# Attention maxima fused with the mask pass, convolutions spread over the attention phase, and an earlier first copy of a gate group

### What does this kernel compute?

```python
def sink_softmax(s, mask, sinks):
    s = jnp.where(mask, s, -jnp.inf)
    sk = sinks[:, :, None, None]
    m = jnp.maximum(jnp.max(s, axis=-1, keepdims=True), sk)
    p = jnp.exp(s - m)
    return p / (jnp.sum(p, axis=-1, keepdims=True) + jnp.exp(sk - m))

def rglru_branch(xr, conv_prev, h_prev, pos, w_conv, b_conv, w_a, b_a, w_i, b_i, lam):
    xp = jnp.concatenate([conv_prev.astype(xr.dtype), xr], axis=1)
    xc = b_conv
    for j in range(CONV_W):
        xc = xc + xp[:, j:j + l] * w_conv[j]
    xb = xc.reshape(b, l, REC_BLOCKS, REC_BW)
    gate_a = jnp.einsum('blnc,ncd->blnd', xb, w_a).reshape(b, l, REC_W) + b_a
    gate_x = jnp.einsum('blnc,ncd->blnd', xb, w_i).reshape(b, l, REC_W) + b_i
    r = jax.nn.sigmoid(gate_a)
    i = jax.nn.sigmoid(gate_x)
    ...
```

### What does the change do?

Four edits. In `maxima` the two mask passes and the reduction that followed them become one `tensor_tensor_reduce` per head, which scales, adds the mask and leaves the maximum. In `weights` the multiplications per head become one `tensor_tensor` over the unit with a broadcast factor. The convolutions 1 to 9 run at steps 2, 4, 6, 8, 10, 12, 14, 16 and 17; before, convolutions 1 to 8 ran at steps 3 to 18, and the ninth in the gate phase. ScalarE copies out the first bank of a gate group after the group's first half-height products (`edges_mm`); before, it waited for the group's whole first chunk.

```diff
-CONV_AT = (3, 6, 9, 11, 13, 15, 17, 18)
+CONV_AT = (2, 4, 6, 8, 10, 12, 14, 16, 17)
...
-                    act.wait_ge(pe_chunk, c + 1)
+                    if j % 2:
+                        act.wait_ge(pe_chunk, c + 1)
...
                     for i in ((3, 4) if part else (0, 1, 2)):
                         t = 5 * half + i
+                        if i == 0:
+                            act.wait_ge(edges_mm, N_G // 2 * l + j // 2 + 1)
+                        if i == 1:
+                            act.wait_ge(pe_chunk, c + 1)
                         nc.scalar.activation(dst[:, t, :], ps[2 + i][:, 0:C], ACT.Sigmoid,
...
-                    per = n * w // 2
-                    for g in range(2):
-                        ins = v.scalar_tensor_tensor(
-                            out=sp[q][:, g * per:(g + 1) * per], in0=ps[2 + 2 * q + g][:, 0:per], scalar=HD ** -0.5,
-                            in1=mask[:, 0:per], op0=ALU.mult, op1=ALU.add)
+                    each = n // 2
+                    for i in range(n):
+                        bank = ps[2 + 2 * q + i // each]
+                        a = w * (i % each)
+                        ins = v.tensor_tensor_reduce(sp[q][:, i * w:(i + 1) * w], bank[:, a:a + w], mask[:, 0:w], HD ** -0.5, -3e38,
+                                                     ALU.add, ALU.max, mx[q][:, i:i + 1])
                     step(ins)
-                    step(v.tensor_reduce(mx[q][:, 0:n], sp[q][:, 0:n * w].rearrange("p (i w) -> p i w", i=n), AX, ALU.max))
...
-                    for i in range(n):
-                        ins = v.tensor_scalar(sp[q][:, i * w:(i + 1) * w], sp[q][:, i * w:(i + 1) * w], rinv[q][:, i:i + 1], None, ALU.mult)
+                    rows = sp[q][:, 0:n * w].rearrange("p (i w) -> p i w", i=n)
+                    ins = v.tensor_tensor(rows, rows, rinv[q][:, 0:n].unsqueeze(2).to_broadcast([P, n, w]), ALU.mult)
                     ins.then_inc(p_norm, 1)
...
                 for j in range(N_G):
                     hi_lo(c0 + C_G + j + 2)
-                    if j == 1:
-                        conv(9)
```

### What did one profiled run look like?

One profiled execution on the slowest core, in us unless ns is written; L12 is line 12 of the kernel. 1 busy time (PEld: TensorE's weight loads), 2 busy tenths in 40 slices (PEclk: granted clock), 3 DMA queues, 4 the chain that ended last, 5 costly groups with the idle time before them and its releaser, 6 DMA issues.

```text
span 1357.2 us, 23976 instructions
## 1 busy us (share of the span) xinstructions
PE 1339.0 (99%) x8383; PEld 1238.5 (91%) x8383; DVE 1077.4 (79%) x1641; ACT 806.5 (59%) x1215; POOL 138.6 (10%) x137
## 2 busy tenths in 40 slices
PE   9999999999999999999999999999999999999997
PEld 9999989999999999999989899997888888888886
DVE  6778999876666664456699999758999999999987
ACT  5456677435333333343566684357888888888885
POOL 3200002002000000001000030021012012022010
PEclk9999999999999999999999999999999999999999
DMA  7533354445444444444423445498999999999991
GB/s 256 167 118 96 108 170 140 146 140 178 146 146 139 141 146 146 141 140 145 155 94 110 156 143 158 156 371 322 408 396 396 396 387 375 396 386 371 405 342 62
DMA packets 83546, 298.32 MB, mean 220 GB/s; under 512 B 9600, under 2 KB 11136, under 8 KB 83456
## 3 DMA queue, kind: packets, MB, share of 16 engines
q1 hardware_dynamic: 77904, 278.26, 57.7%
q0 software_dynamic: 5408, 18.72, 4.7%
q10 hardware_dynamic: 144, 0.14, 0.0%
HBM read 285.50 MB, written 11.58 MB: 219 GB/s over the span
## 4 chain that ended last, share of the span: by engine, by line
PE 83%; DVE 13%; ACT 2%; issue 1%; DMA 1%; SPq 0%; DVEq 0%; ACTq 0%
PE ps L1498 16%; PE ps L1500 16%; PE ps L1499 16%; PE ps L1823 10%; PE ps L1827 10%; PE ps L1824 10%; DVE wlo L942 4%; DVE xc L1082 2%; DVE whi L948 1%; DVE mx L1105 1%; DVE sp L1101 1%; PE ps L1859 1%; DVE xcl L1087 1%; PE ps L1661 1%; PE ps L1814 0%
## 5 line engine op out<-in xcount | busy, mean ns | idle before, releaser
L942 DVE TENSOR_TENSOR wlo<-raw,whi 128x1024 fp32r<-128x1024 f32 x230 | 284.1, 1237 | 122.3 <-ACT whi L555 114.0
L1021 DVE TENSOR_TENSOR mwlo<-mraw,mwhi 128x1024 fp32r<-128x1024 f32 x290 | 343.9, 1222 | 30.0 <-ACT mwhi L555 25.2
L555 ACT ACTIVATE mwhi<-mraw 128x1024 fp32r<-128x1024 f32 x290 | 304.4, 1062 | 59.7 <-PE ps L1827 55.3
L555 ACT ACTIVATE whi<-raw 128x1024 fp32r<-128x1024 f32 (+1 forms) x208 | 216.9, 1046 | 193.9 <-DMA raw<-w_mix 120.1
L1498 PE MATMUL ps<-xuh,whi 128*128 128x336 f32 x576 | 183.4, 318 | 0.8 <-DVE xul L953 0.8
L1499 PE MATMUL ps<-xul,whi 128*128 128x336 f32 x576 | 181.5, 315 | 0.0
L1500 PE MATMUL ps<-xuh,wlo 128*128 128x336 f32 x576 | 181.2, 315 | 0.0
L1498 PE MATMUL ps<-xnh,whi 128*128 128x336 f32 (+1 forms) x544 | 174.4, 321 | 2.9 <-DVE wlo L942 2.8
L1500 PE MATMUL ps<-xnh,wlo 128*128 128x336 f32 (+1 forms) x544 | 170.7, 314 | 0.0
L1499 PE MATMUL ps<-xnl,whi 128*128 128x336 f32 (+1 forms) x544 | 170.7, 314 | 0.0
L1823 PE MATMUL ps<-mwhi,xeh 128*128 128x512 f32 x384 | 152.7, 398 | 0.3 <-ACT xeh L555 0.3
(11 more groups left out here) (327 smaller groups left out, 2580.8 us busy)
## 6 DMA issues: line engine op xcount, KB each, us to landing
mraw<-w_moe SPq DMA_DIRECT2D x292, 512.0 KB, 8.2
raw<-w_mix SPq DMA_DIRECT2D x159, 512.0 KB, 3.5
raw<-w_ffn SPq DMA_DIRECT2D x72, 512.0 KB, 3.5
tok_d<-xt POOLq DMA_DIRECT2D x6, 224.0 KB, 4.7
ysum_d<-zero POOLq DMA_DIRECT2D x3, 448.0 KB, 10.1
ysum<-ysum_d POOLq DMA_DIRECT2D x3, 448.0 KB, 11.3
o_y<-nt SPq DMA_DIRECT2D x8, 168.0 KB, 1.9
kc<-kc_in POOLq DMA_DIRECT2D x2, 512.0 KB, 6.3
```

Of the source, the lines that this page charges most:

```text
L555: return nc.scalar.activation(out, in_, ACT.Copy)
L942: v.tensor_tensor(wlo[c % RING][:, :, :], raw[c % RING][:, :].rearrange("p (k n) -> p k n", n=P), f32(whi[c % RING][:, :, :]), ALU.subtrac ...
L1021: v.tensor_tensor(mwlo[q % MRING][:, :, :], mraw[q % MRING][:, :].rearrange("p (k n) -> p k n", n=512), f32(mwhi[q % MSPLIT][:, :, :]), AL ...
```

### How fast was the old version?

| | before |
|---|---|
| median of 3 runs | 1359.35 us (1359.0 to 1360.27) |
| profiled execution, its own time | 1359.04 us |
| its span, first to last instruction | 1357.2 us |
| TensorE (PE) busy | 1339.0 us, 99% |
| VectorE (DVE) busy | 1077.4 us, 79% |
| ScalarE (ACT) busy | 806.5 us, 59% |
| mean granted TensorE clock | 0.998 |

### What was predicted before the run?

TensorE was taken to bound the kernel; its waits of 5.0 us for low weight parts and 1.0 us for gate copies, less about 1 us that stays, gave some 5 us: 1354.4 us, between 1352.0 and 1358.3 us.

### Did it help?

About level: a run takes 0.48% less time than it did.

| | before | after |
|---|---|---|
| median | 1359.35 us (5 runs, 1359.0 to 1361.54) | 1353.43 us (5 runs, 1352.55 to 1355.36) |
| ratio after to before | | 0.9952, 95% interval 0.9941 to 0.9963 |
| profiled execution and its span | 1359.04 and 1357.2 us | 1352.55 and 1350.7 us |
| VectorE busy | 1077.4 us | 1060.1 us |
| mean granted TensorE clock | 0.998 | 0.998 |

What follows compares the result with a forecast made beforehand.

Steps and rivals of the forecast that it cites:

- only waiting time could be won: Attention and gate phases: TensorE's work stays, so only its waits can go, 5.0 us for low weight parts, 1.0 us for gate copies.
- VectorE's relief: VectorE in each layer: 17 units bring some 6 to 9 us less work, more than its lag near 1.5 us.
- the fused pass: Maxima on VectorE: mask pass stays, maximum made on the way, two-head pieces priced as before; separate reduction of about 0.69 us goes.
- four short pieces: Maxima on VectorE: four pieces of 128 columns cost perhaps 0.1 to 0.2 us more than two of 256.
- The softmax weights: Weights on VectorE: about even; four short multiplications as one pass slightly cheaper, two as one slightly dearer.
- The move of the convolutions: Gate phase: the ninth convolution ahead of the gates takes about 3 us from the queue before the low part 1.43 us late.
- The gate copies: Gate phases: nearly all of TensorE's 1.0 us wait for the sigmoid copies of the gate banks goes.
- The way to a slower kernel: Attention: fused operation over twice a plain pass, VectorE behind with convolutions every second step, waits double: 1364 us; slower given 0.10.

### Why the prediction held, and which of its terms were off

The main cause of the 5.9 us is that the maxima and the mask pass became one operation on VectorE. VectorE splits the weights for TensorE in the same queue, and that queue was too long; about 10 us of it went in each layer. With the softmax edits alone the kernel gained 2.9 us (1359.4 to 1356.5 us; 3.4 us of the 6.1 us in the profiled stretch from the first attention phase to the first gather of the experts), and with all of the change but them it was 2.8 us slower than before (1362.18 us), because the move of the convolutions pays only behind them. The two softmax edits were not run apart; by the distances in VectorE's timeline the maxima bring 10.1 us per layer and the softmax weights 0.3 us.

**That only waiting time could be won, and about how much, was right.** TensorE's work is the same, and its waits for the low weight parts fell from 5.0 to 1.5 us and for the gate copies from 1.0 us to nothing. Forecast were some 5 us and 1354.4 us; measured were 5.9 us and 1353.43 us. That the sum came so close is in part luck, as two of its terms below acted in another way than was said. The waits themselves fell by 4.5 us; the one that was measured from start to start cost somewhat more than its row says. Before, a group of four transposes starts at 701.79 us that the next chunk follows after 0.35 us where it does not wait; with a wait of 0.92 us in its row it followed after 1.52 us, so 1.17 us were lost.

**VectorE's relief was sized well in its pieces and a little low in its sum.** The prediction took 6 to 9 us per layer, pricing the fused pass like the plain one and four short pieces 0.1 to 0.2 us above two long ones. Both held: 256 columns took 420 ns fused and 419 ns plain, and a unit of four pieces took 0.97 us where one of two took 0.80 us. VectorE's busy time fell by 17.3 us (1077.4 to 1060.1 us), 8.7 us per layer, inside what was said. What counts for its queue is the time from start to start: 4 units of four heads saved 0.54 us each, 8 units of two heads 0.71 us and 5 small ones 0.46 us, which makes 10.1 us per layer. The prediction's own terms give 7.5 to 7.9 us for the 12 large units (12 reductions of 0.69 us, less 4 times 0.1 to 0.2 us) and another 2.2 us for the reductions of the 5 small units (about 440 ns each), so its 6 to 9 us was low for them. The softmax weights came out about even, as forecast: 0.79 to 0.61 us for four heads and 0.53 to 0.61 us for two. From start to start the old multiplication grew by about 0.53 ns per column (0.198 us for 128, 0.265 us for 256), the new one by 1.04 ns (0.36 us for 272, 0.61 us for 512).

**The move of the convolutions was taken for a gain by itself, and that step was wrong.** The prediction said that taking the ninth convolution out of the gate phase removes 3 us from the queue ahead of the low part that came 1.43 us late. The 3 us have to go somewhere: with the convolutions moved alone, that wait went, but the attention phases grew from 103.24 to 104.77 us and from 101.49 to 105.09 us, and the kernel took 1362.59 us, 3.2 us more than before. With a convolution in every second step VectorE needed 11.1 us for two steps of the second layer and TensorE 10.2 us. Only after the softmax edits had taken about 0.5 to 0.7 us from each unit did the move fit. Then it was needed: without it, and with the rest of the change, a wait of 1.06 us stood in the second layer's gate phase, since VectorE was at that convolution from 754.94 to 758.17 us, just ahead of the split that TensorE wanted; that kernel took 1355.35 us. With the convolution moved as well, VectorE waited 3.22 us for the data of that chunk, and TensorE's wait was 0.20 us.

**The gate copies were over-sized where they act, and worked further on.** The prediction let their 1.0 us go in full. The waits did go, but TensorE then met the next one, the low part of a chunk that arrives by DMA in a ring of four buffers. With the rest of the change in place the earlier copy shortened the two gate phases by only 0.4 us in all. Behind them it brought another 0.5 us in the first layer and 0.7 us in the second: ScalarE is done with the gates earlier, so VectorE's product of `ig` and `xc`, which waits for the last copy, starts 1.8 to 2.1 us behind the first chunk of the `yr` projection instead of 2.4 to 2.7 us, and the low parts of the chunks behind it come earlier. The times of the kernels with and without the earlier copy differ by 1.5 us on top of the rest, which these 1.6 us account for, and by 1.3 us alone, of which 0.8 us was found in the profiled stretch; where the remainder lies stays open.

**The way to a slower kernel, 1364 us, did not come as named.** It needed a fused operation of over twice a plain pass, which the 420 ns rule out. Its second half, that a convolution in every second step makes VectorE fall behind within attention, is what the kernel with only the convolutions moved did, at 1362.59 us.

### What carries over to other kernels?

Where one engine feeds the bound one from an in-order queue, compare the two engines' time per period (here, for two steps, 11.1 us of VectorE with the convolutions moved alone and 10.2 us of TensorE), and not only the work that stands in front of the late item: moving work out of a phase pays only if the phase that takes it has room, so shorten the queue first and spread it afterwards. Try such edits alone and left out; one of them may cost time by itself and still be worth keeping in the whole. Behind a wait that is removed another can stand close, here the refill of the ring, so a sum of waits is not one edit's gain: the copies' waits of 1.0 us were worth 0.4 us where they stood and 1.2 us further on.

### What did the runs show of the hardware?

The operation that writes a running maximum appears as two instructions in the trace, the pass and a read of the accumulator. The read's record is 83 ns long, but the next pass starts at the same time (both at 93.99 us), so between passes it costs next to nothing: 256 columns take 0.34 to 0.35 us from start to start with it and took 0.33 to 0.34 us in the plain mask pass. Passes of 128 columns take 0.21 to 0.22 us each. Between 66 and 172 us the trace has 42 passes and 42 reads.
